# Warming matmuls, order of own and halo rounds, and place of residual loads in an eight-core decoder layer

### What is the reference?

```python
h = rmsnorm(x, g_pre);  p = h @ w_in                  # 1024 -> 8 x 1024
xa, ga, q, fz, vi, og, gate_a, gate_b = split(p, 8)
ya = rg_lru(causal_dwconv(xa, 4 taps)) * gelu(ga)     # gates: 8 blocks of 128x128
ob = hgrn2(q, fz, vi, lb)                             # 8 heads of 128
yb = rmsnorm_per_head(ob) * silu(og)
za = ya @ w_branch_a;  zb = yb @ w_branch_b
mix = sigmoid(gate_a) * za + sigmoid(gate_b) * zb
x  = x + rmsnorm(mix @ w_out, g_post)
up = causal_dwconv(rmsnorm(x, g_pref) @ w_up, 3 taps) # 1024 -> 2 x 2816
x  = x + rmsnorm((gelu(up_gate) * up_value) @ w_down, g_postf)
```

### What does the change do?

At the front two groups of warming matmuls go and the first shrinks from 8 to 3; the spread of the gain signals each half, and the first scaling and the first v block wait for their half alone. In the branch products the halo rounds of za's last block and of zb's `b` half come behind zb's own rounds, and the own tokens of the mix are turned and copied ahead of the halo's. In the out product and in the first up pair the own rounds of both halves come first and the halo rounds last; the halo tokens are turned into a bank of their own by a new function. Eighteen warming matmuls of the back become four. The reloads of the residual and the gains come behind four up tiles, and the last gain behind eight.

```diff
@@ sync engine (loads)
-                if n == TILE["up0a"]:
+                if n == TILE["up2a"]:
                     sp.wait_ge(kv_done, HEADS)
                     sp.wait_ge(v_moved, 32)
                     sp.wait_ge(o_done, HEADS)
...
-                if n == TILE["up4a"]:
+                if n == TILE["up6a"]:
                     by_halves(g_postf, gain(G_POSTF), g_postf_landed)
@@ scalar engine
-            A(mix_f[:, 0:KT, :].rearrange("p a b -> p (a b)"), bank[4][:, 0:KT * M], ACT.Copy).then_inc(mix_ready_a, 1)
+            A(mix_f[:, 0:KT, HALO:M], own_tokens(4), ACT.Copy).then_inc(mix_ready_a, 1)
...
             root_mean_square(0, out_summed, 1, bank[1][:, 0:1], out_ln, out_rs)
+            act.wait_ge(h2_turned, 1)
+            A(g_f[:, 0:KT, HALO:M], own_tokens(2), ACT.Copy).then_inc(h2_ready_a, 1)
             act.wait_ge(tile_done, TILE["out1b"] + 1)
...
-            act.wait_ge(h2_turned, 1)
-            A(g_f[:, 0:KT, :].rearrange("p a b -> p (a b)"), bank[2][:, 0:KT * M], ACT.Copy).then_inc(h2_ready_a, 1)
@@ vector engine
+                    if t == 0:
+                        dve.wait_ge(g_spread, b + 1)
                     V.scalar_tensor_tensor(out=h_tm[t % 2][:, c], in0=x_in[:, t, c], scalar=col(rs_c, t),
...
-            dve.wait_ge(g_spread, 1)
...
-            dve.wait_ge(tile_done, TILE["za1b"] + 1)
+            dve.wait_ge(za_own, 1)
             V.tensor_tensor(mix_t[:, own_of], bank[2][:, :], sig_a[:, own_of], ALU.mult).then_inc(za_gated, 1)
-            V.tensor_tensor(mix_t[:, halo_of], bank[3][:, halo_acc], sig_a[:, halo_of], ALU.mult).then_inc(za_gated, 1)
...
+            dve.wait_ge(mix_turned, 1)
+            V.tensor_copy(mix_f[:, KT:KD, HALO:M], own_tokens(5)).then_inc(mix_ready_b, 1)
             dve.wait_ge(tile_done, TILE["zb1b"] + 1)
+            V.tensor_tensor(mix_t[:, halo_of], bank[3][:, halo_acc], sig_a[:, halo_of], ALU.mult).then_inc(za_gated, 1)
...
-            dve.wait_ge(mix_turned, 1)
-            V.tensor_copy(flat(mix_f[:, KT:KD, :]), bank[5][:, 0:KT * M]).then_inc(mix_ready_b, 1)
+            dve.wait_ge(mix_turned, 2)
+            V.tensor_copy(mix_f[:, :, 0:HALO], halo_tokens(0)).then_inc(mix_ready_halo, 1)
...
-            dve.wait_ge(h2_turned, 1)
-            V.tensor_copy(flat(g_f[:, KT:KD, :]), bank[3][:, 0:KT * M]).then_inc(h2_ready_b, 1)
+                dve.wait_ge(h2_turned, b + 1)
+                if b == 0:
+                    V.tensor_copy(g_f[:, KT:KD, HALO:M], own_tokens(3)).then_inc(h2_ready_b, 1)
+                else:
+                    V.tensor_copy(g_f[:, :, 0:HALO], halo_tokens(0)).then_inc(h2_ready_halo, 1)
@@ tensor engine, front
-            keep_warm(5, 8)
+            keep_warm(5, 3)
             pe.wait_ge(g_pre_landed, 16)
             for b in range(2):
-                ins = MM(bank[B_GAIN + b][:, :], ones_row[:, :], g_row[:, HALF * b:HALF * b + HALF], start=True, stop=True)
-            ins.then_inc(g_spread, 1)
-            keep_warm(5, 10)
+                MM(bank[B_GAIN + b][:, :], ones_row[:, :], g_row[:, HALF * b:HALF * b + HALF], start=True, stop=True)\
+                    .then_inc(g_spread, 1)
             turn(0)
-            keep_warm(5, 10)
...
-                    pe.wait_ge(h_ready, 2 * t + 2)
                     for b, n in enumerate(tiles):
+                        pe.wait_ge(h_ready, 2 * t + b + 1)
@@ tensor engine, back
+            def turn_halos(b, src):
+                into = bank[b][:, 0:KD * Q].rearrange("p (q v m) -> p q v m", q=4, v=2)
+                for v in range(2):
+                    ins = MM(into[:, :, v, :], src[:, HALF + P * v:HALF + P * v + P],
+                             ident[:, :].rearrange("p (q m) -> p q m", q=4), start=True, stop=True, is_transpose=True)
+                return ins
...
-                if j >= 2:
-                    pe.wait_ge(o_ln, j - 1)
+                if j:
+                    pe.wait_ge(o_ln, j)
...
-            own_rounds(zab, ya, KT, bank[2], False, True, [KT - 1])
-            halo_rounds(zab, ya, KT, za_halo, False, True, [KT - 1]).then_inc(tile_done, 2)
+            own_rounds(zab, ya, KT, bank[2], False, True, [KT - 1]).then_inc(za_own, 1)
             landed(zbb)
             pe.wait_ge(yb_ready, HEADS)
             own_rounds(zbb, yb, KT, bank[0], False, True).then_inc(zb_own, 1)
-            pe.wait_ge(za_gated, 2)
-            halo_rounds(zbb, yb, KT, zb_halo, False, True).then_inc(tile_done, 2)
+            halo_rounds(zab, ya, KT, za_halo, False, True, [KT - 1]).then_inc(tile_done, 2)
+            halo_rounds(zbb, yb, KT, zb_halo, False, False, range(KT - 1))
...
-            turn_own((4, 5), mix_t)
-            pe.wait_ge(conv_step, LRU_TAPS * HEADS)
-            keep_warm(1, 2)
-            pe.wait_ge(mix_made, 2)
-            turn_halo((4, 5), mix_t, HALF).then_inc(mix_turned, 1)
-            keep_warm(1, 4)
+            turn_own((4, 5), mix_t).then_inc(mix_turned, 1)
+            halo_rounds(zbb, yb, KT, zb_halo, False, True, [KT - 1]).then_inc(tile_done, 2)
...
+            own_rounds(outs[0:2], mix_f, 0, bank[6], True, False)
+            pe.wait_ge(mix_made, 2)
+            turn_halos(0, mix_t).then_inc(mix_turned, 1)
+            pe.wait_ge(mix_ready_b, 1)
+            own_rounds(outs[2:4], mix_f, KT, bank[6], False, True).then_inc(out_own, 1)
...
+            halo_rounds(outs[0:2], mix_f, 0, bank[7][:, halo_acc], True, False).then_inc(tile_done, 2)
...
+            MM(bank[1][:, 0:1], fold[:, :], col(ssq, 0), start=True, stop=True).then_inc(out_summed, 1)
+            halo_rounds(outs[2:4], mix_f, KT, bank[7][:, halo_acc], False, True).then_inc(tile_done, 2)
...
-            turn_own((2, 3), h2)
-            keep_warm(0, 4)
-            pe.wait_ge(h2_scaled, 2)
-            turn_halo((2, 3), h2, HALF).then_inc(h2_turned, 1)
-            keep_warm(0, 4)
+            turn_own((2, 3), h2).then_inc(h2_turned, 1)
+            keep_warm(0, 2)
...
+            own_rounds(first[0], g_f, 0, bank[4], True, False)
+            out_halo_summed()
...
+            own_rounds(first[1], g_f, KT, bank[4], False, True)
+            pe.wait_ge(h2_scaled, 2)
+            turn_halos(0, h2).then_inc(h2_turned, 1)
+            keep_warm(1, 2)
+            pe.wait_ge(h2_ready_halo, 1)
+            halo_rounds(first[0], g_f, 0, bank[5][:, halo_acc], True, False).then_inc(tile_done, 2)
+            halo_rounds(first[1], g_f, KT, bank[5][:, halo_acc], False, True).then_inc(tile_done, 2)
+            pe.wait_ge(x1_squared, 2)
...
+            for p in range(1, PAIRS):
```

More of the change, by code:

```diff
@@ L397, in layer @@
         sil_ready = sem("sil_ready")
+        za_own = sem("za_own")
         zb_own = sem("zb_own")
@@ L405, in layer @@
         mix_ready_b = sem("mix_ready_b")
+        mix_ready_halo = sem("mix_ready_halo")
         x_again = sem("x_again")
@@ L427, in layer @@
         h2_ready_b = sem("h2_ready_b")
+        h2_ready_halo = sem("h2_ready_halo")
         up_read = sem("up_read")
@@ L797, in _, with own_tokens @@
             o_root(1)
+            def own_tokens(b):
+                return bank[b][:, 0:KT * M].rearrange("p (a m) -> p a m", m=M)[:, :, HALO:M]
             act.wait_ge(mix_turned, 1)
-            A(mix_f[:, 0:KT, :].rearrange("p a b -> p (a b)"), bank[4][:, 0:KT * M], ACT.Copy).then_inc(mix_ready_a, 1)
+            A(mix_f[:, 0:KT, HALO:M], own_tokens(4), ACT.Copy).then_inc(mix_ready_a, 1)
             def root_mean_square(c, summed, n, src, ln, rs):
@@ L1114, in _, with own_tokens, halo_tokens @@
             V.tensor_tensor(mix_t[:, own_of], mix_t[:, own_of], mix_b[:, own_of], ALU.add).then_inc(mix_made, 1)
+            def own_tokens(b):
+                return bank[b][:, 0:KT * M].rearrange("p (a m) -> p a m", m=M)[:, :, HALO:M]
+            def halo_tokens(b):
+                return bank[b][:, 0:KD * Q].rearrange("p (a m) -> p a m", m=Q)[:, :, 0:HALO]
+            dve.wait_ge(mix_turned, 1)
+            V.tensor_copy(mix_f[:, KT:KD, HALO:M], own_tokens(5)).then_inc(mix_ready_b, 1)
             dve.wait_ge(tile_done, TILE["zb1b"] + 1)
+            V.tensor_tensor(mix_t[:, halo_of], bank[3][:, halo_acc], sig_a[:, halo_of], ALU.mult).then_inc(za_gated, 1)
             V.tensor_tensor(mix_b[:, halo_of], bank[3][:, QUART:2 * QUART], sig_b[:, halo_of], ALU.mult).then_inc(zb_gated, 1)
@@ L1490, in _ @@
-            pe.wait_ge(zb_gated, 2)
-            keep_warm(0, 4)
-            pe.wait_ge(out_squared, 2)
-            MM(bank[1][:, 1:2], fold_q[:, :], col(ssq, 1), start=True, stop=True).then_inc(out_summed, 1)
+            turn_own((4, 5), mix_t).then_inc(mix_turned, 1)
+            halo_rounds(zbb, yb, KT, zb_halo, False, True, [KT - 1]).then_inc(tile_done, 2)
+            outs = tiles_of("out", "a") + tiles_of("out", "b")
+            landed(outs)
+            pe.wait_ge(r_ready, HEADS)
+            pe.wait_ge(o_ln, HEADS)
@@ new lines, in _ @@
+            pe.wait_ge(mix_ready_a, 1)
+            own_rounds(outs[0:2], mix_f, 0, bank[6], True, False)
```

(38 more changed lines are left out.)

### What does the profiler show before the change?

The page is one execution under the profiler, slowest core; times in us unless marked ns, Lnnn a source line. Parts: engine busy times, 40 slices in busy tenths (PEclk is TensorE's granted clock), DMA queues, the critical chain, the costliest instruction groups (busy, mean ns, idle before and its releaser), DMA issues.

```text
span 373.1 us, 6324 instructions; the slowest of 8 cores (369.0 to 373.1 us)
## 1 busy us (share of the span) xinstructions
PE 364.1 (98%) x2573; PEld 221.4 (59%) x2573; DVE 175.6 (47%) x370; ACT 148.3 (40%) x256; POOL 43.4 (12%) x79
## 2 busy tenths in 40 slices
PE   7999999999999999999999999999999999999993
PEld 4988557467585787886585867653445334345320
DVE  0665823406859575146348476645413044325501
ACT  3462811137474651274465544662012232223301
POOL 1001003006041220014031130310000000000000
PEclk9999999999999999999999999999999999999999
DMA  7999799193453523062663619656999999999991
GB/s 221 317 285 314 274 295 324 57 320 133 150 189 114 226 91 135 0 231 93 252 231 114 225 47 325 250 209 142 332 342 292 347 330 343 343 338 344 322 354 41
DMA packets 14053, 86.67 MB, mean 232 GB/s; under 512 B 1719, under 2 KB 2759, under 8 KB 4040
## 3 DMA queue, kind: packets, MB, share of 16 engines
q1 hardware_dynamic: 13474, 86.00, 68.5%
q10 hardware_dynamic: 550, 0.27, 0.3%
HBM read 85.73 MB, written 0.26 MB: 230 GB/s over the span
## 4 chain that ended last, share of the span: by engine, by line
PE 89%; DMA 8%; POOL 0%; ACT 0%; DVE 0%; issue 0%; POOLq 0%
PE bank L1245 24%; PE bank L1255 13%; PE bank L1323 9%; DMA w_raw<-weights_dram 8%; PE bank L1327 8%; PE bank L1324 8%; PE bank L1213 4%; PE bank L1230 4%; PE bank L1235 4%; PE bank L1231 4%; PE bank L1388 2%; PE bank L1365 1%; PE bank L1367 1%; PE bank L1366 1%; PE bank L1219 1%; PE bank L1375 1%
## 5 line engine op out<-in xcount | busy, mean ns | idle before, releaser
L1323 PE MATMUL bank<-h_hi,w_hi 128*128 128x512 f32 x128 | 52.1, 407 | 0.0
L1324 PE MATMUL bank<-h_lo,w_hi 128*128 128x512 f32 x128 | 50.4, 394 | 0.0
L1245 PE MATMUL bank<-w_raw,h_own 128*64 128x512 f32 x160 | 36.5, 598 | 0.0
L1245 PE MATMUL bank<-w_raw,g_f 128*64 128x512 f32 x160 | 36.5, 598 | 0.0
L871 DVE TENSOR_TENSOR w_lo<-w_raw,w_hi 128x2048 fp32r<-128x2048 f32 x12 | 27.3, 2284 | 10.9 <-ACT w_hi L592 10.9
L1327 PE MATMUL bank<-h_hi,w_lo 128*128 128x512 f32 x128 | 32.4, 395 | 0.0
L1323 PEld LDWEIGHTS bank<-h_hi,w_hi 128*128 128x128 f32 x128 | 24.1, 188 | 8.1 <-issue 2.9
L974 DVE TENSOR_SCALAR f_t<-k_t,hc 128x512 f32<-128x512 f32 x8 | 3.9, 486 | 52.9 <-ACT k_t L742 52.9
L565 POOL TENSOR_TENSOR k_t<-k_t,f_t 128x445 f32<-128x445 f32 x8 | 8.3, 1038 | 165.6 <-DVE f_t L979 165.6
L1327 PEld LDWEIGHTS bank<-h_hi,w_lo 128*128 128x128 f32 x128 | 24.1, 188 | 5.7
L1324 PEld LDWEIGHTS bank<-h_lo,w_hi 128*128 128x128 f32 x128 | 24.1, 188 | 4.9
(11 more groups left out here) (220 smaller groups left out, 552.2 us busy)
## 6 DMA issues: line engine op xcount, KB each, us to landing
w_raw<-weights_dram SPq DMA_DIRECT2D x77, 1024.0 KB, 13.8
x_in<-x_dram SPq DMA_DIRECT2D x4, 512.0 KB, 11.0
lru_w<-lru_w_dram SPq DMA_DIRECT2D x1, 1024.0 KB, 22.4
v_own<-v_tm ACTq DMA_DIRECT2D x2, 132.0 KB
valid<-there_dram SPq DMA_DIRECT2D x1, 256.0 KB, 23.6
x_own<-x_dram SPq DMA_DIRECT2D x2, 128.0 KB, 2.6
g_post<-gains_dram SPq DMA_DIRECT2D x2, 128.0 KB, 3.0
g_pref<-gains_dram SPq DMA_DIRECT2D x2, 128.0 KB, 3.1
```

What stands on the lines that cost most here:

```text
L1245: ins = MM(acc[OWN * c:OWN * c + OWN, :], x[:, k0 + k, HALO:M], w_raw[RAW_SLOT[tiles[c]]][:, HALF * k:HALF * k + HALF], start=first and k ...
L1323: MM(psum, part_of(w_hi, k), h_hi[:, k, :], start=k == 0, stop=False)
L1324: MM(psum, part_of(w_hi, k), h_lo[:, k, :], start=False, stop=False)
```

### What were the times without the change?

| | before |
|---|---|
| time, median of 3 | 375.57 us |
| profiled execution: its own time | 374.86 us |
| its span on the slowest core (core 4) | 373.1 us |
| PE busy | 364.1 us (98%) |
| VectorE / ScalarE / GpSimd busy | 175.6 / 148.3 / 43.4 us |
| DMA moved | 86.67 MB, mean 232 GB/s |
| chain that ended last | PE 89%, DMA 8% |
| mean granted TensorE clock, core 4 | 0.999 |

### What was expected?

The prediction took PE, busy 98% of the span, to bound both places. Front 4.6 us plus back 3.7 us, less a little for new waits, gave 367.4 us, range 364.5 to 371.5.

### Faster or slower?

The kernel now needs 2.3% less time.

| | before | after |
|---|---|---|
| time, median | 375.36 us (4 runs) | 366.84 us (4 runs, 366.7 to 366.91) |
| ratio | | 0.9774, 95% interval 0.9758 to 0.979 |
| profiled execution: its own time / span of the slowest core | 374.86 / 373.1 us (core 4) | 366.70 / 364.9 us (core 2) |
| spans of all cores in it | 369.0 to 373.1 us | 363.7 to 364.9 us |
| PE busy | 364.1 us | 354.9 us |

The change takes 8.5 us off.

The account below looks back on a forecast made before the run.

Parts of the forecast that it names:

- TensorE as the limit of both places: Front and back: PE, busy 98% of the span, bounds both places that change and should stay the limit.
- the later loads to cure it: Back: four up tiles ahead of the residual loads use some 8 us of DMA time, at a share of 0.47 only.
- The back, 3.7 us: Between z and the first up pair's end: five warming groups become two of 0.55 us, nothing waits; 3.7 us gained.
- The front, 4.6 us: From spread to v's second block: it waits for its turn until about 16.4 us instead of 21.02; 4.6 us gained.
- The first block was to be ready at 10.6 us: Front: second scaling ends at 8.7 us, slow-clock turn at 9.65, then two copies make v's first block ready at 10.6.
- the slow clock was to cost 2.2 us: Front, start of the v product: its first 4.4 us run at the slow clock, a loss of 2.2 us.
- The strongest counter-case: Branch and out tiles released 3.6 us later hold back the saturated stream; end stays at 376 us; no separate chance given.

### Why was the prediction right in its sum, and where it was not?

**The main cause.** The change takes 8.5 us off (375.4 to 366.8 us), for two reasons. The larger one is at the back, where two limits were level and move together: the new order of the rounds, with fewer warming matmuls, takes 3.75 us off TensorE's path, and the later residual loads let the weight stream keep ahead of it. With the loads alone moved the kernel took 374.0 us, 1.5 less than before. With the new front and the new order but the loads at their old place it took 373.3 us, no less than with the new front alone (372.8 us): the new order had brought TensorE as far ahead at the end of the first up pair as in the changed kernel, and 4.9 us of waits for down weights and a lower clock took it back. Put behind four up tiles in the new order, the same loads are worth 6.5 us (373.3 to 366.8); beside the moved loads the new order is worth 4.4 us (374.0 to 369.6, both with the old front). The other reason is the front, where most of the warming matmuls ahead of v go: 2.8 us (369.6 with the old front in the changed kernel, 366.8 with the new).

**TensorE as the limit of both places.** The forecast took it from PE's 98% busy. At the back that is half true: the weight stream was level with it. DMA was saturated from 260 us on (346 GB/s), and the last down tile was on the chain with a wait of 0.5 us. A PE row without gaps does not say that PE is the only limit. The forecast did name the stream and did count on the later loads to cure it, which held: with the loads moved DMA carries 344 GB/s at 250 to 255 us where it carried 121, the stream is through before 355 us where its last tile landed at 365.3, and no core waits for a down weight. The Trainium skill, page "DMA: Bandwidth & Descriptors", section "Two DMAs through the same engine are not ordered", says that the descriptors in one queue of one DMA engine start in order. The trace agrees with that reading: the first of the residual loads, now behind four tiles of 1 MB, take 13.8 us to land where they took 2.6, and nothing waits for them.

**The back, 3.7 us.** The forecast summed the warming matmuls taken out (3.9 us of records), less a little. Measured were 3.75 us between the first product over the own tokens (q) and the end of the first up pair on the slowest cores. No gap opened where they had stood: in the chain after, halo rounds and products follow one another there, with the four warming matmuls that stay. No run took the warming matmuls out in the old order or kept them in the new one, so what each of the two does alone is not shown.

**The front, 4.6 us.** This is the term that was mis-sized: v's second half block was forecast for 16.4 us instead of 21.02 and started at 18.64, so the trace gives 2.4 us, and the runs give 2.8. Up to the turn the forecast was close (its end at 9.82 us, forecast 9.65). Two steps behind it failed. The first block was to be ready at 10.6 us, by the chain of scaling, turn and copies; it was ready at 11.85, since the first weight tile landed at 9.98 us and VectorE made its high part first. And the slow clock was to cost 2.2 us; the block took 5.5 us (11.89 to 17.38) instead of 2.8, and the turn behind it 1.26 instead of 0.87, 3.1 us in all. With four warming matmuls put in the idle gap ahead of v, the clock was up at v's start on some cores, the slowest among them, and the kernel took 366.2 us, a difference too small to be sure of: on that core v then waited for its second weight tile (copied from 15.55 us on). So once the warming matmuls are gone, the weight tiles set the front.

**What the forecast did not see at the front.** It read one core. That core (4) was one whose clock rose late, at about 14 us; the other seven had it up at about 6 us and reached the first q product at 38.5 to 40.0 us, not 42.3. The median core of the two profiled executions gained only some 0.6 us at the front, and cores 0 and 1 lost 0.6. How many cores are late differs between executions: one of eight in the profile of before, five of eight with the loads alone moved, four of eight with the old front in the changed kernel. What the new front does is to remove the late group: with the old one in the changed kernel the spans were 363.7 to 365.1 and 367.2 to 367.9 us, half of them in each, with the new one 363.2 to 365.2, and the time is that of the slowest core.

**Small terms left out, and luck.** In the down product 1.47 us went with the waits for weights (0.55 and 0.48 idle, and the restarts), and a pause of 0.55 us in the last up product went too. The forecast summed 8.3 us, less a little; 8.5 came. That the sum fits so well is luck: 2.0 us of gain that no term named made up for the 2.2 us missing at the front.

**The strongest counter-case** was that later releases of the branch and out tiles hold the stream back, so that the time stays at 376 us. In the changed kernel DMA's share is 0.86 at 255 to 260 us and 1.05 in the 5 us behind, and PE waits for no tile. Those releases cost nothing visible.

### What carries over to other kernels?

When PE is busy all the time and the last weight tile is still on the chain, two limits are level: take time from PE and from the stream in the same change, and test each half beside the other, since either alone shows little. Issue a batch of small loads when the queue has several large ones ahead of it, if nobody needs them soon. In a kernel on many cores whose time is that of the slowest, look at all cores before pricing a warm-up: a fixed number of warming matmuls costs up to twice as much on the core whose clock rises late (20 records took 4.64 us there and 2.50 us on the quickest core), and that core sets the time.

### What did the runs show of the hardware?

- The clock's rise at the start is a draw for each core and execution. With the same 16 warming records from 2.35 us on, the spread that follows took 1.98 to 2.14 us on seven cores of the kernel before and 3.78 us on the other, whose clock came up only at about 14 us, at the end of the second group of warming matmuls. The Trainium skill, page "TensorE: Matmul & The Clock Gate", section "The HAM clock gate", says that the point of rise varies since the chip's look at activity runs free of the kernel, and gives 500 ns either way. That it varies, the traces show; the two points here lie some 8 us apart, and the measurement decides. At the start of v the late core is 2.2 to 3.8 us behind the others.
- Behind the spread (one row of weights) the clock fell again on five of these seven cores, and stayed up on cores 0 and 1, where the next 20 warming records took 2.50 us. On core 5 the spread ran at the fast level, and the warming matmuls right behind it at the slow one for part of their time, 3.62 us for 20 records, with a granted clock of 0.66 in this stretch. Whether the fall comes from the spread's one row was not tried.

```profile
6.00:7.70 1.70, 1.70 (x5) 0.45 (x4) 0.00 (x0) 0.69 (x4) 0.00 (x0) 1.00 1.07 313
7.70:11.30 3.60, 3.60 (x22) 3.60 (x22) 2.63 (x3) 0.00 (x0) 0.00 (x0) 0.66 0.99 312
```

- The granted clock in the profile does not show the slow level before the first rise. On core 4 the column reads 1.00 while a record of 128 columns takes 0.22 us, twice that of later; only the durations tell.

```profile
9.80:14.00 4.20, 4.20 (x21) 4.20 (x21) 2.54 (x3) 0.00 (x0) 0.00 (x0) 1.00 1.00 298
```

- Behind waits of 1.4, 0.86 and 2.35 us for weights, with 1.94 us of work between them, the clock was down (granted 0.69) in the last 5.4 us of the slowest core of the kernel with the loads put back, which cost some 1.7 us beyond the waits themselves (16 records in 5.35 us, where they take 3.65 at the start of the same product). Waits of this size do not always do it: core 7 of the same execution waited 1.44, 0.80, 1.37 and 0.56 us, and its eight records took 1.94 us behind each of them.
- The pause of 0.55 us in the last up product has no releaser. Six of the eight cores of the kernel before have one, of 0.15 to 1.24 us, and five with the loads alone moved; it is gone on all cores with the front alone, with the old front in the new order, and in the changed kernel, all of which have fewer instructions ahead of it. What it is stays open.
